# The attention layer's residual goes to PSUM by VectorE turns, 16 on-chip transfers and ScalarE copies

**Profiler page.** How to read it: one execution, slowest core, us unless ns; L and a number is a source line. 1 busy time by engine, 2 the same in 40 slices (tenths; PEclk the granted TensorE clock), 3 DMA queues, 4 the chain that set the end, 5 groups by cost and what they waited for, 6 DMA issues and landing times.

```text
span 225.6 us, 3990 instructions
## 1 busy us (share of the span) xinstructions
PE 219.0 (97%) x1616; PEld 208.4 (92%) x1616; DVE 167.2 (74%) x230; ACT 138.0 (61%) x214; POOL 14.6 (6%) x38
## 2 busy tenths in 40 slices
PE   7999999999999999999999999999999999999990
PEld 3899999999999999999999999998999999998880
DVE  2896988798978997959487899769436969547422
ACT  5983997999994977533482906834018560185343
POOL 4685000000000000000000000000000000000000
PEclk9999999999999999999999999999999999999997
DMA  6999677730761360069917256480900540000004
GB/s 194 397 415 426 264 304 260 275 154 3 247 234 80 135 240 0 0 176 415 375 62 270 105 211 234 170 321 0 349 26 0 193 182 3 0 0 0 3 0 186
DMA packets 7937, 38.96 MB, mean 173 GB/s; under 512 B 1008, under 2 KB 1136, under 8 KB 4208
## 3 DMA queue, kind: packets, MB, share of 16 engines
q1 hardware_dynamic: 7632, 38.41, 45.4%
q10 hardware_dynamic: 288, 0.31, 0.4%
HBM read 37.66 MB, written 1.05 MB: 172 GB/s over the span
## 4 chain that ended last, share of the span: by engine, by line
PE 97%; DVE 0%; issue 0%; ACT 0%; POOL 0%; DVEq 0%; POOLq 0%
PE work L276 71%; PE acc L276 25%; PE work L446 1%; PE acc L426 1%; DVE xt L1031 0%; POOL zeros L230 0%; ACT rms L760 0%; ACT gs L756 0%; DVE rinv L1029 0%; DVEq L1028 0%; POOLq L1089 0%
## 5 line engine op out<-in xcount | busy, mean ns | idle before, releaser
L276 PE MATMUL work<-hhi,whi 128*128 128x256 f32 x304 | 88.7, 292 | 0.0
L276 PE MATMUL work<-hhi,wlo 128*128 128x256 f32 x304 | 86.0, 283 | 0.0
L276 PE MATMUL work<-hlo,whi 128*128 128x256 f32 x304 | 85.9, 283 | 0.0
L778 DVE TENSOR_TENSOR wlo<-raw,whi 128x2048 fp32r<-128x2048 f32 (+2 forms) x35 | 70.8, 2043 | 5.0 <-ACT whi L534 4.3
L534 ACT ACTIVATE whi<-raw 128x2048 fp32r<-128x2048 f32 (+2 forms) x35 | 59.0, 1708 | 3.7 <-DMA raw<-w 3.6
L276 PEld LDWEIGHTS work<-hlo,whi 128*128 128x128 f32 x304 | 58.2, 192 | 0.3
L276 PEld LDWEIGHTS work<-hhi,whi 128*128 128x128 f32 x304 | 58.2, 191 | 0.3
L276 PEld LDWEIGHTS work<-hhi,wlo 128*128 128x128 f32 x304 | 58.2, 191 | 0.0
L693 ACT ACTIVATE ix<-work,rtok 128x256 f32<-128x256 f32 x8 | 3.4, 470 | 31.2 <-PE work L276 31.2
L276 PE MATMUL work<-whi,hhi 128*128 128x256 f32 x64 | 18.2, 284 | 0.0
L276 PE MATMUL work<-wlo,hhi 128*128 128x256 f32 x64 | 18.1, 283 | 0.0
(11 more groups left out here) (115 smaller groups left out, 332.6 us busy)
## 6 DMA issues: line engine op xcount, KB each, us to landing
raw<-w SPq DMA_DIRECT2D x29, 1024.0 KB, 5.0
raw<-first SPq DMA_DIRECT2D x8, 256.0 KB, 5.5
rr<-w_r SPq DMA_DIRECT2D x4, 512.0 KB, 5.7
xt<-first SPq DMA_DIRECT2D x4, 256.0 KB, 4.4
raw<-w SPq DMA_DIRECT2D x2, 512.0 KB, 6.9
out_t<-xt SPq DMA_DIRECT2D x3, 256.0 KB, 2.3
sq<-g_last SPq DMA_DIRECT2D x1, 512.0 KB, 4.1
tab<-tables SPq DMA_DIRECT2D x1, 320.0 KB, 6.4
```

What stands on the lines that cost most here:

```text
L276: return pe.matmul(o, w_, x_, start=start, stop=stop, skip_group_check=True)
L778: tt(wlo[s][:, piece(n, c)], raw[n % NRAW][:, piece(n, c)], f(whi[s])[:, piece(n, c)], ALU.subtract)\
```

**Timings so far.**

| | before |
|---|---|
| median of 3 runs | 227.82 us (227.27 to 228.07) |
| the profiled execution's own time | 227.38 us |
| span of that profile | 225.6 us |
| TensorE matmul busy | 219.0 us (97%) |
| VectorE busy | 167.2 us (74%) |
| ScalarE busy | 138.0 us (61%) |
| GpSimd busy | 14.6 us (6%) |
| TensorE's share of the chain that ended last | 97% |
| mean granted TensorE clock, share of full speed | 0.994 |

**Task.**

```python
def reference(x, ...):                      # x: (1, 256, 1024)
    h = rms_norm(x, rg_norm[0])
    x = x + recurrent_mixer(h, ...)         # first layer
    h = rms_norm(x, at_norm[0])
    x = x + attention_mixer(h, ...)         # second layer
    return rms_norm(x, final_norm)

def attention_mixer(h, w_in, w_out, cos, sin):
    q, k, v, gate = jnp.split(h @ w_in, 4, axis=-1)
    q, k = rotary(heads(q)), rotary(heads(k))
    o = attention(q, k, heads(v))           # causal; 256 keys are one block
    return (o * jax.nn.silu(gate)) @ w_out
```

**Patch.**

`start_acc` and its 16 transposes are gone. VectorE transposes `xt` within squares of 32 x 32, in two instructions of 1024 columns, into `sq`. SyncE's queue then issues 16 transfers from SBUF to SBUF, each from one group of 32 partitions of `sq` to one group of 32 partitions of `xt`, 64 KB each. ScalarE waits for all 16 and copies the result to the four PSUM banks in four instructions of 512 columns, ahead of `values(0)`. `P0`'s product waits for each copy. The load of `Q1` is issued ahead of the transfers, that of `K1` behind their issue, and those of the final gains and `V1` when they have all landed.

```diff
@@ SyncE's queue @@
             for n in range(N["O1"], N["Q1"]):
                 load(n)
-            sp.wait_ge(ss_done, 2)
+            load(N["Q1"])
+
+            sp.wait_ge(turned, TT)
+            for i in range(4):
+                for j in range(4):
+                    sp.dma_start(v3(xt[j * SQ:(j + 1) * SQ, :], TT, D)[:, :, i * T:(i + 1) * T],
+                                 v3(sq[i * SQ:(i + 1) * SQ, :], TT, D)[:, :, j * T:(j + 1) * T]).then_inc(moved, 16)
+            load(N["K1"])
+            sp.wait_ge(moved, 16 * 16)
             sp.dma_start(g_bc[:, 0:D], g_last.to_broadcast([P, D])).then_inc(g_in, 16)
-            for n in range(N["Q1"], len(CHUNKS)):
+            for n in range(N["V1"], len(CHUNKS)):
                 load(n)
@@ TensorE @@
-            def start_acc():
-
-                pe.wait_ge(x1_rdy, 4)
-                for t in range(TT):
-                    for k in range(KT):
-                        c = k % 4 * P
-                        pe.matmul(A[2 * t + k // 4][:, c:c + P], xt[:, k * T + t * P:k * T + t * P + P], ident,
-                                  start=k % 4 == 0, stop=False, is_transpose=True,
-                                  skip_group_check=True)
-
@@ TensorE, out_at @@
                     if i in between:
                         between[i]()
+                    if r == 0:
+
+
+                        pe.wait_ge(acc_rdy, i + 1)
@@ TensorE, order of round 0 @@
             key(0)
-            start_acc()
             value(0)
@@ ScalarE @@
             split_hi("Q1")
+            act.wait_ge(moved, 16 * 16)
+            for i in range(4):
+                t, k = i // 2, i % 2 * 4
+                src = xt[:, t * D:(t + 1) * D].rearrange("p (i k q) -> p k i q", i=4, k=KT)[:, k:k + 4]
+                nc.scalar.activation(A[i][:, :].rearrange("p (k i q) -> p k i q", k=4, i=4), src, ACT.Copy)\
+                    .then_inc(acc_rdy, 1)
             values(0)
             split_hi("K1")
@@ VectorE @@
             sum_tiles(2)
             split_lo("S0")
             diagonal(2)
+
+            dve.wait_ge(x1_rdy, 4)
+            for t in range(TT):
+                nc.vector.transpose(sq[:, t * D:(t + 1) * D].rearrange("p (j k q) -> p j k q", j=4, k=KT),
+                                    xt[:, :].rearrange("p (k t j b) -> p t j k b", k=KT, t=TT, j=4)[:, t])\
+                    .then_inc(turned, 1)
             dve.wait_ge(t_in, 16)
             dve.wait_ge(const_rdy, 5)
             dve.wait_ge(rb_rdy, 2)
```

More of the change, by code:

```diff
@@ L23 @@
 RTOP = 2 * ROT - HALF
+SQ = 32
 EPS = 1e-6
@@ L163, in build @@
         xg_rdy, out_v, out_a, out_w = sems("xg_rdy out_v out_a out_w")
+        turned, moved, acc_rdy = sems("turned moved acc_rdy")
         def piece(n, c):
```

**Effect.** The edit cost 3.0% of the run time.

The changed kernel takes 234.84 us (median of 4 runs, 234.18 to 234.97) against 227.94 us before (median of 4, 227.27 to 228.07). The ratio is 1.030, with a 95% interval of 1.028 to 1.033: 6.9 us slower.

The account below looks back on a forecast made before the run. TensorE was taken to bound the kernel where the change acts: 227.82 us less 1.75 for the removed transposes plus 3.9 of standing still before the scores gave 229.97 us; predicted 229.9 us, range 228.3 to 232.5.

Parts of the forecast that it names:

- Removing the transposes saves 1.75 us: On TensorE's almost unbroken chain: the sixteen transposes stand in it with 1.75 us, saved if nothing new makes TensorE wait.
- VectorE's turns fit into an idle gap and take 2.3 to 2.7 us: VectorE, idle 98.08 to 100.31 us awaiting ScalarE's broadcast copy: both turns go there, ending near 100.6; later rotations slip little.
- The issues stand 0.48 us apart: SyncE's queue: 16 transfers issued one after another, 0.48 us apart, the last starting near 107.8 us.
- The landing takes 2.3 us, the copies 2.3 us, the values 0.84 us: Behind the last issue: landing near 110.1 us, ScalarE's four copies to 112.4, scaled values to 113.2.
- TensorE gains 1.75 us and stands still for the stall, and that is the sum: At the scores: start near 113.4 instead of a possible 109.53 us, about 3.9 us of standing still against 1.75 gained.
- The later weights have room: Weights loaded later: the next chunk is split only after the values and multiplied some 10 us later.
- The strongest way to the other side: Issues at 0.3 us, landing under 2 us: values near 110.0, stall 0.5 us, time 226.6 us; faster by over 0.3%: 0.08.

**Why the prediction was wrong.**

The change takes 16 transposes off TensorE, and replaces them by two VectorE turns, 16 transfers from SBUF to SBUF issued by SyncE's queue, and four ScalarE copies. The prediction was 229.9 us (228.3 to 232.5), slower with a chance of 0.80. The time was 234.84 us against 227.94. The direction was right, and so was the wait that it named: the scores wait for the values, the values for the transfers. Two sizes were not right, the length of the row of issues and the cost of a stall, and the second was left out of the sum altogether: 2.1 us were forecast and 6.9 us measured.

**The main cause of the measured outcome** is that ScalarE waits for the last of the 16 transfers before it scales the values that the scores need. The changed kernel's TensorE stood still for 5.36 us there and then ran at half its clock for 6.1 us, which cost 2.8 us more; the 1.75 us of the transposes are all there is against it. With the loads of K1 and V1 and the wait moved so that TensorE needs nothing soon from behind the transfers, all 16 transfers kept, the kernel took 226.96 us beside 228.09 us before.

Point by point:

- *Removing the transposes saves 1.75 us.* Right. In the kernel with the route freed, the time from the attention layer's first product to TensorE's last was 128.29 us, against 130.02 us before.
- *VectorE's turns fit into an idle gap and take 2.3 to 2.7 us.* Right: 2.36 us, with the gap filled and the following multiply started at once.
- *The issues stand 0.48 us apart.* Wrong, and this mis-sized the stall. It was read from loads of 256 KB at the start of the kernel. The 64 KB transfers from SBUF to SBUF stood 0.64 us apart, so that 15 steps took 9.7 us in place of 7.2. With only 12 and only 8 of the transfers the stall was 2.8 and 0.2 us in place of 5.4: 0.65 us for each. The Trainium skill, in Perfetto Trace Analysis, What "DMA-bound" means, says of a solid row of slices on the issuing sequencer's track that it shows descriptors being generated, not data being moved. The trace agrees as far as it goes: SyncE's queue shows 16 slices of 0.60 us with 0.04 us between them, and each landing took 2.0 us.
- *The landing takes 2.3 us, the copies 2.3 us, the values 0.84 us.* Near: 2.0, 2.15 and 0.82 us. The stall came to 5.4 us in place of 3.9.
- *TensorE gains 1.75 us and stands still for the stall, and that is the sum.* This is the step that failed most. The sum left out what a stall does to the products behind it. The granted clock fell to 0.50 while TensorE stood, and the 62 products behind took 10.82 us; after the shorter stalls with 12 and with 8 transfers (2.8 and 0.2 us) they took 8.02 us at the full clock. With the stall filled by products of zeros the clock stayed at 1.00 and the kernel took 233.05 us. The Trainium skill, in TensorE: Matmul & The Clock Gate, Part 1: The HAM clock gate, lists two states of this gate, 1.2 GHz and 2.4 GHz. The rows of this case agree, with 0.50 and 1.00 as the two levels, and values between them only where a stretch holds a change.
- *The later weights have room.* Right for the changed kernel: with K1's and V1's loads ahead of the transfers it still took 234.43 us. But it was the stall that gave them this room. With the stall filled by products of zeros, TensorE waited 0.54 us behind V1's load. With the values freed and V1's load left behind the last landing, TensorE waited 4.2 us for V1 instead, and the kernel took 233.25 us.
- *The strongest way to the other side* (quick issues, a stall of 0.5 us, 226.6 us) came out when only 8 of the 16 transfers were made, at the same 0.64 us for each: a stall of 0.2 us and 226.93 us. That kernel moves only half of the residual; quick issues themselves were never seen. What it takes is a short row of issues or nothing behind it.

The two misses together explain the gap. From the attention layer's first product to the scores the kernel lost 3.8 us, where 2.1 us were forecast, and from the scores to the transposes of the probabilities 2.9 us, where nothing was. So 1.7 us, nearly all of it the longer stall, and 2.9 us of clock make 4.6 of the 4.8 us by which the forecast of the change fell short. The other 0.2 us is not isolated. It is less than the 0.7 us by which the two profiles differ in twelve products of zeros at the start, which the change does not touch.

**What to carry to other kernels.**

To take work off the busiest engine paid here only when nothing which that engine needs soon stood behind the detour in some other engine's program order; look on every queue of the detour, the DMA queue among them, for what comes after the new wait. Price a row of small transfers by the number of issues, with a transfer of the same kind, and not by bytes. And a long stall of TensorE costs more than its length (those of 4.2 and 5.4 us did here, one of 2.8 us did not): add the loss of the products behind it at half the clock, or keep TensorE at work through the stall.

**What the runs showed of the hardware.**

- Sixteen 64 KB transfers from SBUF to SBUF (32 partitions each, pieces of 1 KB) stood 0.64 us apart on SyncE's queue, 0.60 us of it busy. Loads of 256 KB from DRAM had stood 0.48 us apart on the same queue. Each landed 2.0 us after its issue whether 8, 12 or 16 were issued.
- TensorE's clock stayed at its full level after stalls of 2.8 us and 0.2 us, and fell to half with stalls of 4.2 us and 5.4 us: within the two of 5.4 us, and 0.2 us after TensorE had gone on behind the one of 4.2 us. What the fall cost was not fixed by the stall: 2.8 us in the changed kernel and 1.6 us in the one with its loads issued early, both after 5.4 us, with 6.1 us and 3.3 us at half the clock after TensorE went on.
- Products of zeros in bfloat16, 24 in 5.35 us, were enough to hold the clock through the wait.
- Twelve such products at the very start of the kernel, the same in every kernel here, took between 4.12 and 5.30 us in the eight profiles, and so shifted all that follows.
- VectorE turned 128 x 1024 float32 in squares of 32 x 32 in 1.22 us, which is 1.2 ns a column; its multiply of 512 columns took 0.69 us, 1.3 ns a column.
